# One projection matmul per attention iteration, in a PSUM bank of its own

**Profile.** How to read it: one execution, slowest core, us unless ns; L and a number is a source line. 1 busy time by engine, 2 the same in 40 slices (tenths; PEclk the granted TensorE clock), 3 DMA queues, 4 the chain that set the end, 5 groups by cost and what they waited for, 6 DMA issues and landing times. The chain is left out here.

```text
span 2470.2 us, 49295 instructions; the slowest of 8 cores (2444.8 to 2470.2 us)
## 1 busy us (share of the span) xinstructions
PE 2030.4 (82%) x17408; PEld 1105.5 (45%) x17408; DVE 1046.4 (42%) x1636; ACT 1515.0 (61%) x1853; POOL 616.3 (25%) x410
## 2 busy tenths in 40 slices
PE   0208771299999999999999999695899999999997
PEld 0104330155555555555555555474344444444443
DVE  4366761233343333333433333384545544544532
ACT  0225540099999999999999999585333433433321
POOL 1020899500000000000000000593133333333332
PEclk9959995599999999999999999897899999999998
DMA  9249530333344447344434433614664564465443
GB/s 178 24 48 211 155 137 26 66 76 74 65 94 77 91 91 146 83 98 93 101 81 108 93 81 66 202 40 123 202 154 129 121 155 130 115 162 132 116 96 68
DMA packets 312172, 266.01 MB, mean 108 GB/s; under 512 B 207952, under 2 KB 239440, under 8 KB 307152
## 3 DMA queue, kind: packets, MB, share of 16 engines
q1 hardware_dynamic: 220608, 195.48, 29.3%
q0 software_dynamic: 64528, 59.15, 15.9%
q10 hardware_dynamic: 26800, 8.23, 1.6%
HBM read 229.17 MB, written 95.40 MB: 131 GB/s over the span
## 5 line engine op out<-in xcount | busy, mean ns | idle before, releaser
L939 ACT ACTIVATE PTp<-psa 128x1024 bf16<-128x1024 f32 x1024 | 1015.0, 1022 | 53.5 <-PE psa L882 6.1
L882 PE MATMUL psa<-QT,KT 96*128 96x512 bf16 x2048 | 611.1, 379 | 36.3 <-ACT PTp L939 24.0
L893 PEld LDWEIGHTS psa<-VA,PTp 128*128 128x128 bf16 x8192 | 385.3, 97 | 246.2 <-issue 2.0
L893 PE MATMUL psa<-VA,PTp 128*128 128x65 bf16 x8192 | 416.1, 193 | 0.6 <-ACT PTp L939 0.6
L1535 PE MATMUL psa<-c_hT,wg 128*128 128x512 bf16 x1536 | 366.2, 382 | 3.6 <-DMA wg<-wsc 3.4
L1362 ACT ACTIVATE gth<-psa,bgh 128x512 f32<-128x512 f32 x192 | 131.9, 687 | 295.9 <-PE psa L1535 295.9
L859 PE MATMUL psa<-zh,wzz 128*128 128x512 bf16 x1024 | 305.6, 380 | 2.0 <-issue 2.0
L988 DVE CAST zo<-psa 128x512 bf16<-128x512 f32 x128 | 88.5, 691 | 423.1 <-PE psa L859 423.1
L882 PEld LDWEIGHTS psa<-QT,KT 96*128 96x128 bf16 x2048 | 161.5, 97 | 206.4 <-issue 98.0
L1535 PEld LDWEIGHTS psa<-c_hT,wg 128*128 128x128 bf16 x1536 | 149.8, 98 | 184.6 <-issue 10.0
L1550 PE MATMUL psa<-zT,wbr 128*128 128x512 bf16 x768 | 195.8, 379 | 4.0 <-DVE zT L1397 2.5
(11 more groups left out here) (217 smaller groups left out, 2315.7 us busy)
## 6 DMA issues: line engine op xcount, KB each, us to landing
wg<-wsc SPq DMA_DIRECT2D x192, 256.0 KB, 2.7
wzz<-wsc SPq DMA_DIRECT2D x64, 512.0 KB, 4.4
xt<-x SPq DMA_DIRECT2D x32, 512.0 KB, 8.3
zsc<-zo SPq DMA_DIRECT2D x64, 256.0 KB, 2.8
out<-x POOLq DMA_DIRECT2D x32, 512.0 KB, 4.1
out<-ot POOLq DMA_DIRECT2D x32, 512.0 KB, 6.3
zT<-zsc SPq DMA_DIRECT2D x24, 512.0 KB, 6.7
wsc<-w_in POOLq DMA_DIRECT2D x40, 256.0 KB, 5.1
```

Source lines behind the costliest of these rows:

```text
L882: o = pe.matmul(PS[2 * (n % 2) + i][:, :], lhsT=T["KT"][h % 2][0:96, kt * 128:(kt + 1) * 128], rhs=T["QT"][qi % 2][0:96, :], start=True, s ...
L893: o = pe.matmul(PS[4 + qi % 2][:, q * 65:(q + 1) * 65], lhsT=T["PTp"][n % 3][:, i * 512 + q * 128:i * 512 + (q + 1) * 128], rhs=T["VA"][h ...
L939: act.activation(out=T["PTp"][n % 3][:], in_=T["PSP"][n % 2][:, :], func=AF.Exp, scale=scale).then_inc(S["m_p"], 1)
```

**Old kernel.**

- time, median of 3 runs: 2477.83 us (2476.49 to 2479.78)
- the profiled execution's own time: 2471.76 us
- its span, slowest core: 2470.2 us
- TensorE busy in the span: 2030.4 us (82%)
- ScalarE busy: 1515.0 us (61%)
- VectorE busy: 1046.4 us (42%)
- exponentials of the attention stage (L939): 1024 of 1022 ns, 1015.0 us busy
- extra-projection matmuls (L859): 1024 of 380 ns, 305.6 us busy

**Task.**

```python
proj = rms_norm(x) @ w_in                      # u, z_ssm, c_q, c_kv, k_rope, z_mla, q_mem, z_mem, gates
y_ssm = s5_branch(u, ...)
q = (rms_norm(c_q) @ w_q_up)                   # 8 heads, 64 plain + 32 rotary columns
kv = (rms_norm(c_kv) @ w_kv_up)                # 8 heads, 64 key + 64 value columns
s = q_nope . k_nope + q_rope . k_rope
y_mla = softmax(s * 96 ** -0.5) @ v
y_mem = memory_branch(q_mem, mem)
merged = sum(gate_b * ((silu(z_b) * y_b) @ w_branch_b))
x = x + rms_norm(merged @ w_out)
```

**Patch.** Each iteration p issues matmul p % 8 of extra-projection chain p // 8. The chains have bank 6 for themselves and semaphores of their own; queries, keys, values and transposes share bank 7 and wait for the use just before. The last matmul of a chain goes ahead of the iteration's values. The places of the other side jobs and VectorE's order of emptying move with it.

```diff
-Q_AT, TR_AT, KV_AT, Z_AT = 5, 13, (12, 14), (0, 7)
+Q_AT, TR_AT, KV_AT = 2, 10, (5, 13)
...
-        return PS[6 + turn[key] % 2]
+        return PS[7]
...
-        if turn["kv", h, j] > 2:
-            pe.wait_ge(S["m_free"], turn["kv", h, j] - 2)
+        pe.wait_ge(S["m_free"], turn["kv", h, j] - 1)
...
-    def z_part(qi, i, part):
+    def z_part(qi, i, k):
 
         c = qi // NQ
-        if part == 0:
-            if turn["z", qi, i] > 2:
-                pe.wait_ge(S["m_free"], turn["z", qi, i] - 2)
+        if k == 0:
+            if qi + i > 0:
+                pe.wait_ge(S["m_zf"], 2 * qi + i)
...
-        for k in range(2 * part, 2 * part + 2):
-            o = pe.matmul(side("z", qi, i)[:, :], lhsT=T["wzz"][qi % 2][:, i, k, :], rhs=T["zh"][c % 2][:, k, :], start=(k == 0), stop=(k == 7))
-        if part == 3:
-            o.then_inc(S["m_side"], 1)
+        o = pe.matmul(PS[6][:, :], lhsT=T["wzz"][qi % 2][:, i, k, :], rhs=T["zh"][c % 2][:, k, :], start=(k == 0), stop=(k == 7))
+        if k == 7:
+            o.then_inc(S["m_zs"], 1)
...
-        if p == 0:
-            z_part(qi, 0, 0)
+        if p % 8 == 7:
+            z_part(qi, p // 8, 7)
         values(n)
-        for i in range(2):
-            if p > 0 and p - Z_AT[i] in range(4):
-                z_part(qi, i, p - Z_AT[i])
+        if p % 8 < 7:
+            z_part(qi, p // 8, p % 8)
...
-        z_out(qi, 0)
         if ("q", qi + 1) in turn:
             q_out(qi + 1)
-        z_out(qi, 1)
         if ("kv", h + 1, 2 * qg) in turn:
             kv_out(h + 1, 2 * qg)
+        z_out(qi, 0)
         if qi > 0 and ("t", qi - 1) in turn:
             rows_out(qi - 1)
         if ("kv", h + 1, 2 * qg + 1) in turn:
             kv_out(h + 1, 2 * qg + 1)
+        z_out(qi, 1)
         normed(qi)
```

More of the change, by code:

```diff
@@ L701, in m_uses @@
         for p in range(NPAIR):
-            if p in Z_AT:
-                add("z", qi, Z_AT.index(p))
             if p == Q_AT and qi + 1 < NITEM:
@@ L732, in m_sp @@
 def m_sp(sp, H, T, S):
-    turn = m_uses()
     ks = H["ksc"]
@@ L741, in load_z @@
         if qi >= 2:
-            sp.wait_ge(S["m_side"], turn["z", qi - 2, 1])
+            sp.wait_ge(S["m_zs"], 2 * qi - 2)
         sp.dma_start(out=T["wzz"][qi % 2][:], in_=H["wsc"][2 * qg:2 * qg + 2].rearrange("m p k c -> p m k c")).then_inc(S["ld_wzz%d" % (qi % 2)], 16)
@@ L746, in load_h @@
         if c >= 2:
-            sp.wait_ge(S["m_side"], turn["z", 8 * c - 9, 1])
+            sp.wait_ge(S["m_zs"], 16 * c - 16)
         sp.dma_start(out=T["zh"][c % 2][:], in_=H["hsc"][c]).then_inc(S["ld_zh%d" % (c % 2)], 16)
@@ L751, in store_z @@
         h, qg = divmod(qi, NQ)
-        sp.wait_ge(S["m_free"], turn["z", qi, 1])
+        sp.wait_ge(S["m_zf"], 2 * qi + 2)
         sp.dma_start(out=H["zsc"][h][:, 2 * qg:2 * qg + 2], in_=T["zo"][qi % 2][:]).then_inc(S["st_z%d" % (qi % 2)], 16)
@@ L843, in q_proj @@
         h, qg = divmod(qi, NQ)
-        if turn["q", qi] > 2:
-            pe.wait_ge(S["m_free"], turn["q", qi] - 2)
+        pe.wait_ge(S["m_free"], turn["q", qi] - 1)
         for k in range(2):
@@ L848, in q_proj @@
         o.then_inc(S["m_side"], 1)
-    def z_part(qi, i, part):
+    def z_part(qi, i, k):
         c = qi // NQ
-        if part == 0:
-            if turn["z", qi, i] > 2:
-                pe.wait_ge(S["m_free"], turn["z", qi, i] - 2)
+        if k == 0:
+            if qi + i > 0:
+                pe.wait_ge(S["m_zf"], 2 * qi + i)
             pe.wait_ge(S["ld_wzz%d" % (qi % 2)], 16 * (qi // 2 + 1))
             pe.wait_ge(S["ld_zh%d" % (c % 2)], 16 * (c // 2 + 1))
-        for k in range(2 * part, 2 * part + 2):
-            o = pe.matmul(side("z", qi, i)[:, :], lhsT=T["wzz"][qi % 2][:, i, k, :], rhs=T["zh"][c % 2][:, k, :], start=(k == 0), stop=(k == 7))
-        if part == 3:
-            o.then_inc(S["m_side"], 1)
+        o = pe.matmul(PS[6][:, :], lhsT=T["wzz"][qi % 2][:, i, k, :], rhs=T["zh"][c % 2][:, k, :], start=(k == 0), stop=(k == 7))
+        if k == 7:
+            o.then_inc(S["m_zs"], 1)
     def turn_rows(qi):
         qg = qi % NQ
-        if turn["t", qi] > 2:
-            pe.wait_ge(S["m_free"], turn["t", qi] - 2)
+        pe.wait_ge(S["m_free"], turn["t", qi] - 1)
         pe.wait_ge(S["m_o"], qi + 1)
@@ L984, in z_out @@
     def z_out(qi, i):
-        dve.wait_ge(S["m_side"], turn["z", qi, i])
+        dve.wait_ge(S["m_zs"], 2 * qi + i + 1)
         if i == 0 and qi >= 2:
             dve.wait_ge(S["st_z%d" % (qi % 2)], 16 * (qi // 2))
-        dve.tensor_copy(out=T["zo"][qi % 2][:, i, :], in_=side("z", qi, i)[:, :]).then_inc(S["m_free"], 1)
+        dve.tensor_copy(out=T["zo"][qi % 2][:, i, :], in_=PS[6][:, :]).then_inc(S["m_zf"], 1)
     def normed(qi):
@@ L1592 @@
 a_tab a_tw st_o0 st_o1 st_u0 st_u1 st_h0 st_h1
-ld_wq wsc st_wz ld_wzz0 ld_wzz1 ld_zh0 ld_zh1 st_z0 st_z1 m_side m_free m_qT m_sc m_p m_pv m_rinv m_o st_x ld_d k_out k_mm k_d st_k st_k2 st_u2
+ld_wq wsc st_wz ld_wzz0 ld_wzz1 ld_zh0 ld_zh1 m_zs m_zf st_z0 st_z1 m_side m_free m_qT m_sc m_p m_pv m_rinv m_o st_x ld_d k_out k_mm k_d st_k st_k2 st_u2
 ld_s0 ld_s1 ld_s2 ld_s3 s_x0 s_x1 s_x2 s_x3 s_x4 s_x5 s_c0 s_c1 s_c2 s_c3 s_c4 s_c5 s_at s_y s_gelu st_y0 st_y1 st_y2 st_y3
```

**Forecast.** Iterations were bound by TensorE (1.11 us) or the exponential-scores ring (0.955); spread, 16 × 0.955 = 15.28 plus side jobs and waits made 16.06, 39 us less over 64 items. Part kept back: 2443 us, range 2418 to 2470.

**Outcome.** The kernel now needs 0.62% more time.

| | before | after |
|---|---|---|
| time, median of 5 runs | 2477.83 us | 2492.54 us |
| ratio, 95% interval | | 1.0062 [1.0042, 1.0081] |
| TensorE / ScalarE busy in the span | 2030.4 / 1515.0 us | 2038.8 / 1497.5 us |
| first exponential of the stage, mean of 8 cores | 488.4 us | 499.5 us |
| first to last exponential, mean of 8 cores | 1068.1 us | 1073.4 us |

The prediction's sum said 39 us less, and its forecast was 2443 us; the kernel became about 15 us slower (0.62% of 2477.83). The medians take in every run, some of them in a slower state of the chip; the ratios compare fast runs alone with the kernel before, timed beside each kernel, so gains in us are worked out from the ratios. The last two rows of the table are means of the first and last start of the exponentials on each core: the stage starts 11 us later and it also lasts 5 us longer.

What follows compares the result with a forecast made beforehand.

Steps and rivals of the forecast that it cites:

- The prediction's sum: Attention stage: a changed item sums to 16.06 us, 0.61 less than before; times 64 items, 39 us less.
- iterations with two projection matmuls: Old attention items: bound by TensorE, scores 0.44, values 0.24, projections 0.43 us, no gap, 1.11 us in all, eight an item.
- the ring of exponential, scores and next exponential: Attention iterations without projections: exponential, scores into its bank, next exponential there, 0.955 us each, though TensorE's work is 0.68.
- one matmul (0.89 us of TensorE work) hides under it: Changed plain iteration: 0.44 + 0.24 + 0.21 us on TensorE, below 0.955, so 16 iterations take 15.28 us.
- The rival named for a slower kernel: Projection matmul adds half its 0.21 us to each iteration: item 17.7 us, kernel about 2545 us; slower had chance 0.12.
- the sum for the old item: Old attention item: eight iterations at 1.11, seven at 0.955, one with a query projection about 1.1, giving 16.7 us.
- the iteration with the query projection: One iteration in each old attention item, put at about 1.1 us.
- perhaps 0.1 an item in waits: Between projection chains: draining the single bank takes 0.69 us, next first matmul about 1.1 us later; perhaps 0.1 us an item.
- 0.15 to 0.2 over, 1.3 times an item: Key or value steps in the items: each 0.15 to 0.2 us over the iteration, 1.3 times an item, 0.22 us.

**Why the prediction was wrong.**

An item is the 16 iterations for 512 queries of one head; the stage has 64. A chain is eight projection matmuls that add up in one PSUM bank, which VectorE then copies out; an item has two.

**The main cause: a wait in the wrong place of a list.** Giving the projection chains one bank made the next chain's first matmul wait for the copy of the last one, twice an item. That wait stood ahead of two waits for inputs that were long there, and the load queue of TensorE passed those two only once the first had opened: at one such place the copy ended at 1014.52 us, the waits were passed at 1014.6, 1014.7 and 1014.8, and the matmul started at 1014.89. From the copy's end to the matmul it is 0.36 us in the median; with the bank's wait put last it is 0.15. With nothing changed but this order, the kernel took 2467.03 us, 0.9961 of the kernel before, where the change as made had 1.0062: 25 us, enough to turn a slower kernel into a faster one. In the kernel before the same order of waits did no harm, since a chain's bank was free by the time its first matmul came: ahead of all its 1024 projection matmuls TensorE stood idle for 2.0 us in sum, in one place. The Trainium skill, page "Perfetto Trace Analysis", section "Identifying Dependency Chains", says that an instruction that waits on several engines may have event instructions put ahead of it for the further conditions. Here the program itself writes each wait as an instruction, and the trace has a record for each, 51 ns long, 0.11 us apart in the median.

**Right: what bounded the stage, and what the spread is worth in a plain iteration.** The prediction said that iterations with two projection matmuls run at TensorE's 1.11 us, that the others run at the ring of exponential, scores and next exponential, 0.955, and that one matmul (0.89 us of TensorE work) hides under it. So it was: the iterations at 1.11 are gone and 0.92 and 0.99 alternate, 0.955 in the mean. The ring closes in the changed kernel's rows (medians of plain iterations, worked out from starts and ends): an exponential of 1.02 us, 0.14 from its end to the scores, 0.22 between the two score matmuls, 0.53 from the second to the next exponential in that bank pair, 1.91 together for two iterations. The rival named for a slower kernel, that the matmul would not hide, did not happen. With both side banks used in turn again, in the items and in the prologue, the kernel took 2446.40 us, ratio 0.9895: a gain of 26 us, two thirds of the 39 that the sum said. In part the sum for the old item met the measured one by luck: it put the iteration with the query projection at about 1.1 us, but that one took 0.99, and a place at the item's end with 1.02 stood in for it.

**Wrong: "perhaps 0.1 an item in waits" for draining the single bank.** This is the step that failed. It set a copy of 0.69 us against 1.1 us until the bank is wanted, and so found almost nothing. The way from chain to chain is longer than the copy: in the median 0.49 us at the start of an item and 0.55 in its middle from the last matmul's start to the copy's start, 0.69 of copy, 0.36 from its end to the next matmul, 1.54 and 1.61 together. With the bank's wait put last it is 1.32 and 1.39, and with a second bank, where no chain waits for that copy, 1.26. The two iterations that carry the wait took 1.17 and 1.30 us against 0.955, 0.56 an item instead of 0.1. Taking the second bank alone (two banks in turn, prologue left slow) shortened the stage by 30.2 us and gave 2461.01 us, ratio 0.9942. Three quarters of these 30.2 us are the order of the waits (22.6); the other 7.6 are left to the single bank as such.

**Wrong by omission: the prologue.** Twelve key and value steps and a query step run ahead of the first item. They too were moved into one bank, where TensorE and VectorE can only take turns: each step took 1.54 us, which had been the price of two. The prediction looked at the items alone. From first step to first scores it took 24.03 us instead of 15.01; with this alone put back the kernel took 2484.44 us, 0.32% (8 us) less than with the change as made.

**Undersized: the key and value steps, "0.15 to 0.2 over, 1.3 times an item".** With both banks used in turn again (2446.40 us) an item of an even head with two key steps took 16.37 us and one without any 15.74, so a key step costs 0.3 us over the iteration; in the kernel before, both took 16.55. By the item lengths the key and value steps cost some 22 us in all, where 14 were forecast. TensorE's rows show why it exceeds the 0.21 us of its 512 columns. A key step (L831) in the changed kernel and one (L835) in the kernel before:

```profile
813.96 0.38 PE L853 MATMUL psa<-zh,wzz 128*128 128x512 bf16 x1
814.27 0.40 PE L831 MATMUL psa<-ckvnT,wkv 128*64 128x512 bf16 x1
814.61 0.60 PE L875 MATMUL psa<-QT,KT 96*128 96x512 bf16 x2
...
811.34 0.41 PE L893 MATMUL psa<-VA,PTp 128*128 128x65 bf16 x8
811.68 0.40 PE L835 MATMUL psa<-ckvnT,wkv 128*64 128x512 bf16 x1
812.02 0.60 PE L882 MATMUL psa<-QT,KT 96*128 96x512 bf16 x2
```

From the projection matmul to the scores it is 0.65 us, where two matmuls of 512 columns that follow one another on the full array take 0.43: 0.09 more ahead of the key step and 0.12 more behind it, the same at all 56 key steps from 500 to 1500 us. In the kernel before it is the same 0.09 (the values take 0.24) and 0.12. These steps use a 128 by 64 part of the array between jobs on the full one. The Trainium skill, page "TensorEngine Tiling (Array Packing)", section "Tiling Modes", says that a change of tiling mode drains TensorE; the added time on both sides of the step agrees with it, though no run here isolates it. In the old places, iterations without projections, the ring's slack hid this: there an item took 16.55 us with and without key steps.

**The sum.** The spread gives 27 us of stage time, not 39. The bank between the chains takes 30 back and the prologue 9: 12 us slower, against about 15 measured (10 to 20 by the interval). Of the 54 us between the sum and the result, the bank is the largest part.

**Open.** With the change, the projection weights of an item are asked for about four iterations later, as their buffer comes free at the item's end. In one item in mid-stage one core of eight waited 6.1 us for them in the profiled execution; before the change none did. Late weights are not all of it: in that same item seven of the eight cores lost 1.3 to 5.6 us before the change too, without a wait for weights, and the cause of that is open. An earlier load was not tried.

**What to carry to other kernels.**

When work is spread so that a buffer is handed back and forth in every round, price the whole way (end of the writer, hand-over, copy, hand-over back, every wait that is queued behind), not the copy alone. Put the wait that will really block last, and those that are satisfied by then ahead of it, so that they are passed meanwhile. And follow a shared helper's change to all its callers: a bank taken from the loop was also taken from the prologue.

**What the runs showed of the hardware.**

- A wait that is satisfied is not free when it stands behind a blocked one: three waits in a row on TensorE's load queue, the first of them blocked, were passed 0.11 us apart in the median (1014.6, 1014.7 and 1014.8 us at one place), and reordering them alone was worth 25 us over 127 places, 0.2 us each.
- The exponential of 1024 columns has a record of 1022 ns but can start 0.92 us after the one before; the ring over two bank pairs settles at 0.92 and 0.99 in turn, 1.91 us for two.
- A matmul of 512 columns on half the array's columns between matmuls on the full array added 0.09 us ahead of it and 0.12 us behind it to its own 0.22, in both kernels.
